# Windowed attention in an encoder layer: the chunk loop written out, with queries stored per chunk, scores by row halves, and bias, minimum and sink folded into fewer instructions

**Profile.** The page is one execution under the profiler, slowest core; times in us unless marked ns, Lnnn a source line. Parts: engine busy times, 40 slices in busy tenths (PEclk is TensorE's granted clock), DMA queues, the critical chain, the costliest instruction groups (busy, mean ns, idle before and its releaser), DMA issues.

```text
span 2595.4 us, 33146 instructions
## 1 busy us (share of the span) xinstructions
PE 2368.6 (91%) x12571; PEld 2155.4 (83%) x12571; DVE 1057.6 (41%) x1983; ACT 999.4 (39%) x1676; POOL 1207.8 (47%) x629
## 2 busy tenths in 40 slices
PE   6999815977785799999999999999999999999998
PEld 6999814544443799999999999999999999999998
DVE  3687766059936433224332233231243231242212
ACT  4555311345552343344433334332333332343333
POOL 3544483025410455555455545444444444555554
PEclk9999958999996899999999999999999999999999
DMA  5544400200025454444543335433345333344443
GB/s 141 142 134 122 89 4 1 4 14 0 0 26 181 117 146 130 122 119 147 158 122 106 116 98 171 134 102 106 106 122 161 111 103 108 108 128 134 130 122 106
DMA packets 533462, 272.03 MB, mean 105 GB/s; under 512 B 95116, under 2 KB 527045, under 8 KB 533317
## 3 DMA queue, kind: packets, MB, share of 16 engines
q1 hardware_dynamic: 533317, 270.06, 36.7%
HBM read 252.65 MB, written 17.43 MB: 104 GB/s over the span
## 4 chain that ended last, share of the span: by engine, by line
PE 67%; DVE 1%; DMA 0%; SPq 0%; ACT 0%; issue 0%; ACTq 0%
PE ffn_bank L138 22%; PE ffn_bank L139 22%; PE ffn_bank L140 22%; PE ffn_bank L2323 1%; PE ffn_bank L2227 1%; DMA ffn_w_raw<-in_w_out 0%; DVE ffn_xm_lo L2060 0%; PE ffn_bank L2248 0%; SPq L1835 0%; DVE ffn_xT L2072 0%; DVE ffn_bank L2093 0%; DVE ffn_yrow L2143 0%; ACT ffn_xm_hi L1949 0%; SPq L1832 0%; SPq L1864 0%
## 5 line engine op out<-in xcount | busy, mean ns | idle before, releaser
L1928 POOL TENSOR_TENSOR ffn_w_lo<-ffn_w_raw,ffn_w_hi 128x1024 fp32r<-128x1024 f32 (+1 forms) x380 | 889.1, 2341 | 865.8 <-ACT ffn_w_hi L1937 865.6
L138 PE MATMUL ffn_bank<-ffn_xf_hi,ffn_w_hi 128*128 128x386 f32 (+5 forms) x1760 | 626.1, 356 | 5.7 <-DVE ffn_xf_lo L2124 5.7
L139 PE MATMUL ffn_bank<-ffn_xf_lo,ffn_w_hi 128*128 128x386 f32 (+5 forms) x1760 | 623.3, 354 | 0.0
L140 PE MATMUL ffn_bank<-ffn_xf_hi,ffn_w_lo 128*128 128x386 f32 (+5 forms) x1760 | 622.1, 353 | 0.0
L1937 ACT ACTIVATE ffn_w_hi<-ffn_w_raw 128x1024 fp32r<-128x1024 f32 (+1 forms) x380 | 391.5, 1033 | 579.4 <-PE ffn_bank L140 358.4
L138 PEld LDWEIGHTS ffn_bank<-ffn_xf_hi,ffn_w_hi 128*128 128x128 f32 x1760 | 331.9, 189 | 20.8 <-issue 6.3
L139 PEld LDWEIGHTS ffn_bank<-ffn_xf_lo,ffn_w_hi 128*128 128x128 f32 x1760 | 333.0, 189 | 12.3
L140 PEld LDWEIGHTS ffn_bank<-ffn_xf_hi,ffn_w_lo 128*128 128x128 f32 x1760 | 332.5, 189 | 12.1
L138 PE MATMUL ffn_bank<-ffn_h_hi,ffn_w_hi 128*128 128x384 f32 (+2 forms) x880 | 312.0, 355 | 3.6 <-DVE ffn_xT L2072 3.6
L140 PE MATMUL ffn_bank<-ffn_h_hi,ffn_w_lo 128*128 128x384 f32 (+2 forms) x880 | 310.1, 352 | 0.0
L139 PE MATMUL ffn_bank<-ffn_h_lo,ffn_w_hi 128*128 128x384 f32 (+2 forms) x880 | 309.7, 352 | 0.0
(11 more groups left out here) (350 smaller groups left out, 3178.7 us busy)
## 6 DMA issues: line engine op xcount, KB each, us to landing
ffn_w_raw<-in_w_gate SPq DMA_DIRECT2D x220, 256.0 KB, 3.3
ffn_w_raw<-in_w_up SPq DMA_DIRECT2D x220, 256.0 KB, 3.2
ffn_w_raw<-in_w_down SPq DMA_DIRECT2D x160, 256.0 KB, 3.1
pin_w_raw<-in_w_in SPq DMA_DIRECT2D x120, 256.0 KB, 3.4
ffn_w_raw<-in_w_out SPq DMA_DIRECT2D x160, 128.0 KB, 2.8
ffn_w_raw<-in_w_down SPq DMA_DIRECT2D x80, 192.0 KB, 2.6
mixed<-z_t SPq DMA_DIRECT2D x40, 208.0 KB, 2.2
pin_xrow<-in_x_prompt SPq DMA_DIRECT2D x15, 512.0 KB, 5.9
```

The lines of the kernel that those rows point to most:

```text
L138: pe.matmul(out, w_hi, x_hi, start=first, stop=False)
L139: pe.matmul(out, w_hi, x_lo, start=False, stop=False)
L140: return pe.matmul(out, w_lo, x_hi, start=False, stop=last)
L1928: pool.tensor_tensor(w_lo[n % 3][:, 0:c], w_raw[n % 2][:, 0:c], w_hi[n % 3][:, 0:c].bitcast(F32), ALU.subtract).then_inc(s_lo, 1)
```

**Starting point.**

| | us |
|---|---|
| median of 3 runs | 2600.63 |
| lowest and highest | 2597.19, 2600.97 |
| the profiled execution, its own time | 2597.43 |
| its span, first to last instruction | 2595.4 |
| busy PE, DVE, ACT, POOL | 2368.6, 1057.6, 999.4, 1207.8 |

**Computes.**

```python
q = rmsnorm(zq.reshape(bsz, l, N_HEADS_Q, HEAD_DIM), p['q_norm'])
...
logits = jnp.einsum('bnqhgd,bnkhd->bnhgqk', qg, kc.astype(jnp.float32)) * HEAD_DIM ** -0.5
logits = logits + rel_bias_block(table, lq, lk).reshape(N_HEADS_KV, grp, lq, lk)
logits = jnp.where(valid[None, :, None, None, None, :], logits, NEG_INF)
sink = sinks.astype(jnp.float32).reshape(N_HEADS_KV, grp)[:, :, None, None]
m = jnp.maximum(logits.max(axis=-1, keepdims=True), sink)
p = jnp.exp(logits - m)
p = p / (p.sum(axis=-1, keepdims=True) + jnp.exp(sink - m))
o = jnp.einsum('bnhgqk,bnkhd->bnqhgd', p, vc.astype(jnp.float32))
```

**Change tried.**

- The hardware loops go: all 33 steps are written out on every engine.
- The normed queries are written by L1271 (of the new file) straight into `q_by`, two tiles in which each chunk's queries of two heads stand next to each other; one lies in the part of `z_t` that held the gate. A piece of 416 columns is cut at the chunk borders, into two instructions. `stage_q` goes.
- A score matmul contracts 64 rows, one key head's half of the partitions, for queries and keys alike.
- `biased` is one instruction per group that adds bias and scores, scales by minus one eighth, and keeps the minimum, starting from minus the sink (`tensor_tensor_reduce`); the bias is held eight times larger. It writes to `minus`, of which there are two, and not in place.
- Minus the sink is a 193rd column of `minus`, so that the exponential's sum holds it; the sink's own exponential and the two instructions that served it go.
- `values` reads the values where they are; `stage_v` goes.
- The output is taken out of PSUM by DVE and not by ACT.
- New waits: DVE's `biased` for the exponentials of chunk n - 2, ACT's `exps` for the transposes and the inverse of chunk n - 4, DVE's `inverse` for the scaling of chunk n - 4.

The diff, cut:

```diff
-        qs = [m.sb(f"qs{i}", [P, 2 * QT * CHUNK]) for i in range(2)]
-        vs = [m.sb(f"vs{i}", [P, 2 * P]) for i in range(2)]
-        logit = [m.sb(f"logit{i}", [P, 4 * KEYS]) for i in range(4)]
...
+        q_by = [Z[:, 2 * AW:2 * AW + 2 * COLS], m.sb("q_by1", [P, 2 * COLS])[:]]
+        minus = [m.sb(f"minus{i}", [P, 4 * (KEYS + 2)]) for i in range(2)]
+        prob = [m.sb(f"prob{i}", [P, 4 * (KEYS + 2)]) for i in range(4)]
...
+            for n in range(STEPS):
+                pool.wait_ge(s_exp, n + 1)
                 pool.wait_ge(s_inv, n + 1)
                 np_, nk = 2 * queries(n), keys(n)
...
+                p = probs(n)[:, :, 0:nk]
+                pool.tensor_tensor(p, p, inv[n % 4][0:np_, :].unsqueeze(2).to_broadcast([np_, 4, nk]), ALU.mult).then_inc(s_prob, 1)
...
                 for c in range(4):
-                    lg = logit[s][0:np_, c * nk:(c + 1) * nk]
-                    act.activation(lg, lg, ACT.Exp, bias=neg[s][0:np_, c:c + 1], accum_out=rs[s][0:np_, c:c + 1])
-                act.activation(es[s][0:np_, :], sd[s][0:np_, :], ACT.Exp).then_inc(s_exp, 1)
...
+                    ins = act.activation(probs(n)[:, c, 0:nk + 1], logits(n)[:, c, 0:nk + 1], ACT.Exp, scale=-1.0,
+                                         bias=low[n % 4][0:np_, c:c + 1], accum_out=rs[n % 4][0:np_, c:c + 1])
+                ins.then_inc(s_exp, 1)
...
-                for kv in range(2):
...
-                    ins = dve.scalar_tensor_tensor(out=l3[:, :, hidden:nk], in0=s3[:, :, hidden:nk], scalar=HD ** -0.5, in1=b3[:, :, hidden:nk],
-                                                   op0=ALU.mult, op1=ALU.add)
+                if n >= 2:
+                    dve.wait_ge(s_exp, n - 1)
...
+                for c in range(4):
+                    kv, g = c // 2, c % 2
+                    ins = dve.tensor_tensor_reduce(out=lg[:, c, hidden:nk], in0=sb_[2 * (n % 2) + kv][0:np_, g * nk + hidden:(g + 1) * nk],
+                                                   in1=b[0:np_, c * nk + hidden:(c + 1) * nk], scale=-HD ** -0.5, scalar=sk[0:np_, c:c + 1],
+                                                   op0=ALU.add, op1=ALU.min, accum_out=low[n % 4][0:np_, c:c + 1])
                 ins.then_inc(s_biased, 1)
...
+            def evacuate_o(n):
 
                 dve.wait_ge(s_pv, n + 1)
...
+                dve.tensor_copy(columns(n), ob[n % 2][:, 0:QT * nq].rearrange("p (m q) -> p m q", m=QT)).then_inc(s_o, 1)
...
-                for kv in range(2):
-                    for g in range(2):
-                        q0 = kv * QT * CHUNK + g * 2 * nq
-                        ins = pe.matmul(sb_[2 * s + kv][0:2 * nq, g * nk:(g + 1) * nk], qs[s][:, q0:q0 + 2 * nq], kbuf[:, ds(at, nk)],
-                                        start=True, stop=True)
+                for g in range(2):
+                    for kv in range(2):
+                        rows = slice(kv * HD, (kv + 1) * HD)
+                        ins = pe.matmul(sb_[2 * (n % 2) + kv][0:np_, g * nk:(g + 1) * nk], queries_of(n, g)[rows, :],
+                                        kbuf[rows, at:at + nk], start=True, stop=True)
                 ins.then_inc(s_score, 1)
```

More of the change, by code:

```diff
@@ L1073, in attend @@
         s_vt, s_vrow, s_kt, s_krow = m.sem("v_turned"), m.sem("v_rows"), m.sem("k_turned"), m.sem("k_rows_done")
-        s_stage_q, s_stage_v, s_score, s_biased, s_max, s_exp, s_prob = (m.sem(n) for n in ("stage_q", "stage_v", "score", "biased", "max", "exp", "prob"))
+        s_score, s_biased, s_exp, s_prob, s_sink = (m.sem(n) for n in ("score", "biased", "exp", "prob", "sink"))
         s_inv, s_pt_rest = m.sem("inv"), m.sem("pt_rest")
         s_turn, s_pt, s_pv, s_o = m.sem("turn"), m.sem("pt"), m.sem("pv"), m.sem("o")
-        s_small, s_out = m.sem("small"), m.sem("out")
+        s_out = m.sem("out")
         VROWS = SEQ // P + (SEQ // P + 1) + 2
-        def have(n):
-            return not isinstance(n, int) or 0 <= n <= NCH
         def sample(n):
-            return isinstance(n, int) and n == NCH
+            return n == NCH
         def queries(n):
@@ L1254, in step @@
[L1254 to L1268, removed]
+                act.activation(pt1[n % 2][:, 0:cols], tb[0][:, 0:cols], ACT.Copy).then_inc(s_pt, 1)
@@ L1307, in _ @@
             dve.wait_ge(s_bias, 4)
-            small = Chain(dve, s_small)
-            def biased(n, s):
-                b, sk = (bias_s, sink_s) if sample(n) else (bias, sink)
+            dve.tensor_scalar(less[:], sink[:], -1.0, None, ALU.mult).then_inc(s_sink, 1)
+            dve.tensor_scalar(less_s[:], sink_s[:], -1.0, None, ALU.mult).then_inc(s_sink, 1)
+            for t in minus:
+                dve.tensor_scalar(t[:].rearrange("p (g k) -> p g k", g=4)[:, :, KEYS], sink[:], -1.0, None, ALU.mult)
@@ L1314, in biased @@
+            dve.tensor_scalar(minus_s[:].rearrange("p (g k) -> p g k", g=4)[:, :, KEYS_S], sink_s[:], -1.0, None, ALU.mult).then_inc(s_sink, 1)
+            dve.wait_ge(s_sink, 3)
+            def biased(n):
+                b, sk = (bias_s, less_s) if sample(n) else (bias, less)
                 np_, nk = 2 * queries(n), keys(n)
[L1315 to L1319, removed]
+                hidden = max(0, WINDOW - n * CHUNK)
@@ new lines, in inverse, with evacuate_rest @@
+            def inverse(n):
+                np_ = 2 * queries(n)
+                dve.wait_ge(s_exp, n + 1)
+                if n >= 4:
+                    dve.wait_ge(s_prob, n - 3)
+                dve.reciprocal(inv[n % 4][0:np_, :], rs[n % 4][0:np_, :]).then_inc(s_inv, 1)
+            def evacuate_rest(n):
+                dve.wait_ge(s_turn, n + 1)
+                if n >= 2:
+                    dve.wait_ge(s_pv, n - 1)
+                cols, rest = 4 * 2 * queries(n), keys(n) - P
+                dve.tensor_copy(pt2[n % 2][0:rest, 0:cols], tb[1][0:rest, 0:cols]).then_inc(s_pt_rest, 1)
@@ new lines, in evacuate_o @@
+            def evacuate_o(n):
+                dve.wait_ge(s_pv, n + 1)
+                nq = queries(n)
+                dve.tensor_copy(columns(n), ob[n % 2][:, 0:QT * nq].rearrange("p (m q) -> p m q", m=QT)).then_inc(s_o, 1)
+            for i in range(STEPS + 5):
+                if i < STEPS:
+                    biased(i)
+                if 0 <= i - 1 < STEPS:
+                    inverse(i - 1)
+                if 0 <= i - 3 < STEPS:
+                    evacuate_rest(i - 3)
+                if 0 <= i - 5 < STEPS:
+                    evacuate_o(i - 5)
@@ L1476, in values @@
                 ins.then_inc(s_pv, 1)
-            def step(i, s):
-                if have(i):
-                    scores(i, s % 2)
-                if have(i - 3):
-                    turn(i - 3, (s - 3) % 4)
-                if have(i - 4):
-                    values(i - 4, s % 2)
-            for i in range(4):
-                step(i, i)
-            with pe.Fori(1, NCH // 4) as j:
-                for s in range(4):
-                    step(4 * j + s, s)
-            for i in range(NCH, NCH + 5):
-                step(i, i % 4)
+            for i in range(STEPS + 4):
+                if i < STEPS:
+                    scores(i)
+                if 0 <= i - 3 < STEPS:
+                    turn(i - 3)
+                if 0 <= i - 4 < STEPS:
+                    values(i - 4)
```

181 lines of the change are left out of this document (71 added, 110 removed).

**Estimate beforehand.** DVE was taken to bound the chunk loop at 5.18 us a step; with PE then setting 3.3, the loop saves 62 us and the query norm adds 2.6: 2597.43 becomes 2538, forecast as 2539 us, range 2527 to 2562.

**Effect.** The edit saved 2.6% of the run time.

The changed kernel takes 2529.78 us (median of 4, 2528.55 to 2531.72) beside 2598.91 of the kernel before on the same chip (4 runs): ratio 0.9735, 95% interval 0.9721 to 0.975. The forecast was 2539, 9 us too high. The profiled execution took 2531.72 (span 2529.9). On another chip, five more runs gave 2539.28 beside 2605.01: 0.9747 (0.9733 to 0.9761).

The account below looks back on a forecast made before the run.

Parts of the forecast that it names:

- The hold: Chunk loop: DVE's value copies are held while POOL works, 1.35 us a step, which goes when they are removed.
- Written-out code: Listed at no cost: it fetches more instructions, but other parts of the kernel are written out too.
- DVE's step: VectorE's work per chunk-loop step after the change: 3.0 us (2.6 to 4.1).
- The scan's pace: Rival: fused instruction as slow as the scan, DVE's step 3.9, with signals 4.0, kernel 2560; chance 0.16.
- the count of instructions: Rival: DVE's loop step goes by its 11 instructions, not their columns; 3.5 us, kernel 2544; chance 0.06.
- PE's step: PE's work per chunk-loop step after the change: 3.2 us (2.8 to 3.6), larger than DVE's.
- signals: Chunk loop: 0.1 us a step for signals between engines, making PE's 3.2 into 3.3.
- the extra change of shape: PE's loop step: scores and transposes no longer share a tile shape, costing 0.15 us more per step.
- The drain: End of the chunk loop: the last chunk's own chain after its scores, some 8.5 us.
- halves one after another: Rival: score row halves don't run together, scores stay 1.30, step 3.7 with signals, kernel 2550; chance 0.13.
- The lower clock: Rival: PE is granted the lower clock in the loop, step 5.8 us, kernel 2618, slower than before; chance 0.03.
- The norm of the queries: Ahead of the loop: 20 pieces each split into two DVE instructions, adding 2.6 us (0.8 to 4.9).

Follow-up runs that it names:

- same_half: Changed kernel with all four score matmuls of a step on the lower 64 rows; 2606.71 us beside 2605.01 for the kernel before.
- min_not_fused: Changed kernel with bias, minimum and sink in four separate instructions again; 2542.85 us beside 2608.35 for the kernel before.
- before_written_out: Kernel before with its four hardware loops turned into written-out steps, nothing else; 2565.12 us beside 2604.6 for the kernel before.
- one_shape: Changed kernel with the second value group contracting 128 rows, the lower 64 zero; 2535.28 us beside 2604.6, ratio 0.9732.

**Why the prediction was right.**

By its steps, in the profiled executions' spans: the loop gave 68.4 (forecast 62), the attention ahead of the loop cost 4.9 (2.6), what lies ahead of the attention moved by 2.0 on its own, and what lies behind the loop did not move (1863.3 us in both).

- **The hold**: its size was right (1.35; a held copy takes 1.50 and a free one 0.21, and written out alone the step fell by 1.4). Its condition was missed. The step that failed is "Written-out code", priced at nothing: alone it is worth 39 us, since it lets the copies start ahead of POOL. The sum came out because the removed copies would have taken the same hold away. Writing out was enough by the runs, removing the copies by the rows, and the prediction credited the one that adds 1.9 us to the other. That the sum came out in spite of this was luck.
- **DVE's step**, 2.43 for 3.0: the fused pair costs 0.34, not 0.48, as the read of the minimum adds no time of its own. The scan's pace and the count of instructions fell with it. The Trainium skill (VectorE: DVE Perf Modes, Rules for kernel authors) advises against fusing for speed; here fusing took 0.7 us off DVE's step, and 0.10 off the kernel's.
- **PE's step**, 3.04 for 3.2 and with signals 3.3, which is most of the 9 us: scores and the extra change of shape took 0.85 for 0.87 + 0.15. The 0.1 for signals was not paid, since PE waits for no one. The drain, from the last score to the end, took 9.6 for 8.5.
- **The rivals**: halves one after another would be step 3.7 by the prediction, 3.68 in same_half at the upper clock. The lower clock came in same_half, with a step of 6.85 and the time of the kernel before: the mechanism was real, and 0.03 was perhaps little for it. In the changed kernel it did not come on the first chip (1.00 in the loop), but on the other it stood at the head of the loop, from 571.2 to some 583 us, and the loop took 2.4 us more:

```profile
570.00:580.00 10.00, 8.09 (x41) 6.16 (x40) 6.00 (x41) 7.09 (x27) 2.79 (x2) 0.50 0.01 2
580.00:600.00 20.00, 20.00 (x146) 12.17 (x144) 14.77 (x66) 15.14 (x59) 9.27 (x8) 0.91 0.01 2
```

- **The norm of the queries** was mis-sized, 1.2 for 2.6. Its lines answer to the earlier trace rows:

```profile
L1271 DVE SCALAR_TENSOR_TENSOR z_t<-z_t,att_gq,att_bank x20: 240/426/615, 538.9 to 546.1; 128x384 f32<-128x384 f32 x10, 128x32 f32<-128x32 f32 x10
L1271 DVE SCALAR_TENSOR_TENSOR att_q_by<-z_t,att_gq,att_bank x20: 240/428/615, 546.4 to 553.7; 128x384 f32<-128x384 f32 x10, 128x32 f32<-128x32 f32 x10
```

They take 15.1 us from 538.9; the old 20 pieces took 13.9. The rest of the 4.9 goes with the clock; no run has set the clock alone apart. The attention ahead of the loop in the changed kernel, then in the kernel before:

```profile
507.50:563.30 55.80, 49.41 (x147) 22.85 (x147) 23.05 (x53) 23.44 (x66) 4.33 (x10) 0.91 0.08 18
```

```profile
509.50:560.40 50.90, 44.80 (x147) 20.95 (x147) 20.39 (x33) 22.99 (x66) 6.48 (x13) 1.00 0.09 20
```

The granted clock is 0.91 after 1.00, and PE is busy 4.6 us longer with the same 147 instructions. In min_not_fused, with the same norm at 0.97, the stretch takes 53.0; in before_written_out, with the old norm at 0.97, 51.7.

Of the loop's 68.4 the hold is 38.4 (171.5 to 133.1). Of the other 30 the halves side by side are some 20, by same_half, and the fusing some 3, each undone alone in the changed kernel; the rest (queries stored per chunk, the sink's column) was not taken apart.

**What to carry to other kernels.**

Where an instruction takes seven times what its columns need, look at what started just before it on the other engine, and move it ahead of the instruction that releases that engine; here that move alone was worth some 40 us, in one run, where the whole change was worth 69. An edit that seems to cost nothing can still move starts by 0.2 us: ask which orders of start hang on so little. When the bound changes engine, price what comes next: each edit of the rest pays only down to PE's step.

**What the runs showed of the hardware that was not expected.**

- A VectorE copy of 128 columns inside SBUF took 0.19 to 0.23 us when it started before GpSimd's instruction, even by 0.04; when it started 0.02 to 0.68 us after, it ended with it, and took 0.87 to 1.52. Out of PSUM such a copy took 0.25 to 0.28 in either order.
- Matmuls on the two halves of the rows overlap whatever their order in the queue (step 3.04 in both orders); one half alone takes 1.49 in place of 0.85. The Trainium skill (TensorEngine Tiling (Array Packing), Key Properties) says that tiles work independently and that a change of shape drains the array; 0.85 and one_shape's 0.15 agree.
- With one half of the rows idle in the scores, PE was granted the lower clock for over 100 us of unbroken work.
